# Five attention stages: where the product steps are placed between the heads

## The chip, the core and the metric

The kernel runs on one core of a Trainium2 chip. The metric is the device time of one execution in microseconds (us). In this text PE is the matrix engine, ACT the engine that evaluates functions, DVE the vector engine, POOL the general engine, and SP the queue that issues most transfers. Each engine runs its own instructions in the order in which they were written, and waits on semaphores for the others.

## What is computed

Two transformer blocks follow one another on 256 latent and 256 context tokens of width 1024. The change is in the second block, which has two layers. A layer projects its normed input, lets three kinds of heads attend, and mixes their outputs:

```python
for l in range(DEPTH):                      # DEPTH = 2
    last = l == DEPTH - 1
    ...
    (na_q, na_k, na_v, m_q, m_k, m_v, d_q, d_k, d_v, z, gm) = mixer_inputs(h, *params)
    ...
    o_na = neighbourhood_attend(na_q, na_k, na_v, cna_k, cna_v, na_rpb[l])    # 8 near heads
    o_mla = ... softmax_attend(qb, m_k_all, m_v_all, MLA_SCALE) ...           # 8 latent heads
    o_diff = ... diff_attend(qb, d_k_all, d_v_all, lam, DIFF_SCALE) ...       # 4 differential heads
    x_new = x + gate[:, None] * merge_branches(o_na, o_mla, o_diff, z, gm, w_br[l], w_out[l])
    if not last:                            # the context is attended and merged too
        ...

def merge_branches(...):
    y = (sigmoid(g_na) * ((o_na * silu(z_na)) @ w_br_l[0]) + sigmoid(g_mla) * (...) + sigmoid(g_diff) * (...))
    return y @ w_out_l
```

Everything is float32; a product is made from three passes over operands that are split into a high and a low part.

## The kernel before, in words

**Stages.** In each layer the heads are attended in three stages, and in each of them a stream of unrelated products, the *fill*, is laid between the heads so that PE has work while ACT and DVE do the softmax. `attend_pairs` with r = 0 takes the near heads, its fill is `LatentFill`: ten column tiles of 8 product steps, 80 steps. `attend_pairs` with r = 1 takes the latent heads, and `attend_maps` the differential ones; their fill is `MixFill`: 16 tiles, 96 steps, in four groups of 24 steps. A group has two gate tiles of 8 steps (a product with the layer's input, then a sigmoid on ACT) and two branch tiles of 4 steps (a product with an earlier head's output, then a multiplication with the gate on DVE); the tiles end at steps 8, 16, 20, 24, 32 and so on. One step is three matmuls.

Below, the five stages in which the change alters something are named by kind and layer: **L0** (latent heads, first layer), **M0** (differential heads, first layer), **N1** (near heads), **L1** (latent heads) and **M1** (differential heads), these three in the second layer. The near heads of the first layer get the same numbers before and after. In the first layer a stage has N = 16 units (a pair of heads, or a differential head with its two maps, for one block of 128 queries) and matmuls of 512 columns; in the second layer, which is the last, N = 8 units and 256 columns.

**A unit.** For unit n PE issues in this order: the scores of unit n + 1, the transposes of unit n (`turn`), the value products of unit n - 1, and then the fill steps from the mark of unit n - 1 up to `marks[n]`. Ahead of unit 0 stand the scores of unit 0 after `early` fill steps, and the fill up to step `lead`. The scores of n + 1 wait for the exponentials of unit n (they use the same PSUM banks), `turn(n)` for the normalised or combined probabilities of DVE.

ACT issues for unit n: the roundings of the weight slots up to `fill.lead(start(n))`, the two exponentials of unit n + 1, the copy of the transposed probabilities of unit n, and then, for each fill tile that ends in this unit's share, a rounding of the slot three further on and, for a gate tile, the sigmoid. DVE issues for unit n: the splits of the same slots (line 231, each waits for ACT's rounding of line 221), the row maxima of unit n + 1, its normalisation or combination, and then, for each tile that ends in the share, further splits and, for a branch tile, the multiplication (L3689). `finish`, `subnorm` and `gate` of `attend_maps` close a group of four heads on DVE. So the marks decide not only how much PE does between two heads, but also in which unit ACT and DVE serve a tile.

**What else orders the work.** The fill tiles go through two (`LatentFill`) or three (`MixFill`) PSUM banks in turn, so a tile can start only after the one two or three before it has been read out. Weight slots go round a ring of four: SP loads slot n + 4 when slot n is split, ACT rounds it, and DVE (POOL in `LatentFill`) splits it. In N1 POOL also adds a mask to a bias that SP brings for each unit from memory (L3292, L3273); SP issues it behind the weight loads of that unit.

Lines: marks `fill_marks` L3219; `attend_pairs` L3225 with `early`, `lead` and `marks` at L3237 to L3239; scores L3316, turn L3326, values L3339, exponentials L3383; `LatentFill` L3462, its products L3505; `MixFill` L3574, its products L3655 in `mix_tensor`, its sigmoid L3673; `attend_maps` L3710, scores L3763, turn L3771, values L3782, rows turned L3792, exponentials L3830, copy L3838, maxima L3867, combine L3878 to L3882.

Of the kernel before, what the change touches and what calls it, by code (L numbers as in the profile page):

```python
# [22 lines left out]
KD = D // P  # L23
# [2606 lines left out]
def attention_layer(b, l, out):  # L2630
    last = l == DEPTH - 1
    seg = LAT if last else ALL
    st = ExitStack()
    with st:
        o = b.sb(st, "att_o", [P, 3, BW // P, T])
        with ExitStack() as heads:
            qk = b.sb(heads, "att_qk", [P, 2 * BW // P, T])
            m = {"q": qk[:, 0:BW // P], "k": qk[:, BW // P:], "v": b.sb(heads, "att_v", [P, TT, BW])}
            input_norm(b, l)
            project_heads(b, l, "na", seg, {**m, "z": o[:, 0]})  # L2640
            with ExitStack() as latent:
                at = b.nc.sbuf_base
                n = {"q": qk, "k": b.sb(latent, "mla_k", [P, MLH, T]), "v": m["v"], "z": o[:, 1], "spare": o[:, 2, 0:2]}
                with ExitStack() as ranks:
                    size = QL // P * T
                    c = {"cq": [b.nc.alloc_sbuf_tensor_at(f"mla_cq_{x}_{l}", [P, QL // P, T], F32, offset=at + 4 * size * i)
                                for i, x in enumerate(("hi", "lo"))],
                         "ckv": [b.sb(ranks, f"mla_ckv_{x}", [P, KVL // P, T]) for x in ("hi", "lo")],
                         "kr": o[0:MQK, 2, 2],
                         "rate": b.sb(ranks, "mla_token_rate", [P, 2, TT])}  # L2650
                    with ExitStack() as fill:
                        attend_pairs(b, l, 0, {**m, "z": o[:, 0]}, last, LatentFill(b, fill, l, seg, c, o[:, 1]))
                    project_latent(b, l, seg, n, c)
                with ExitStack() as fill:
                    attend_pairs(b, l, 1, n, last, MixFill(b, fill, l, 0, seg, o))
            project_heads(b, l, "diff", seg, {**m, "z": o[:, 2]})
            with ExitStack() as fill:
                attend_maps(b, l, {**m, "z": o[:, 2]}, last, MixFill(b, fill, l, 1, seg, o))
        merge(b, l, seg, o, out)
# [559 lines left out]
def fill_marks(N, steps, first):  # L3219


    return [first + (steps - first) * n // (N - 1) for n in range(N)]


def attend_pairs(b, l, r, m, last, fill):  # L3225
# [3 lines left out]
    near = r == 0  # L3229
# [4 lines left out]
    N = len(units)  # L3234
    NEAR = 2 * PAIRS if near else 0
    S = fill.steps // N
    early = 0 if near else S // 2  # L3237
    lead = S + S // 2
    marks = fill_marks(N, fill.steps, lead + 2 * S // 3)  # L3239
    OUT, SCORE, TURNED = 0, (4, 5), (6, 7)  # L3240
    st = ExitStack()
    with st:
# [467 lines left out]
def attend_maps(b, l, m, last, fill):  # L3710
# [4 lines left out]
    units = [(gq, h) for gq in range(len(groups)) for h in range(DFH)]  # L3715
    N = len(units)
    S = fill.steps // N
    early, lead = S // 2, S + S // 2
    marks = fill_marks(N, fill.steps, lead + 2 * S // 3)
    SCORE, TURNED, OUT, FLIPPED = (4, 5), 6, 7, 0  # L3720

    def flipped(gq):
# [490 lines left out]
```

How the kernel before makes its waits and increments, by code:

```python
    def load(self, sp, upto):  # L189
        for n in range(self.issued, min(upto + 1, len(self.slots))):
            src, kt, w, _ = self.slots[n]
            if n >= RAW:
                sp.wait_ge(*self.slot_free(n - RAW))
            sp.dma_start(self.slot(n), src.rearrange("(k p) w -> p k w", p=P))\
              .then_inc(self.tick(f"weights_in_{n % RAW}", 16), 16)
            self.issued = n + 1
# [15 lines left out]
    def round_weights(self, act, upto):  # L212
        upto = min(upto, len(self.slots) - 1)
        for n in range(self.next_split["act"], upto + 1):
            if self.slots[n][3]:
                if self.round_nth[n] > RING:
                    name, count = self.split_release[self.round_nth[n] - 1 - RING]
                    act.wait_ge(self.sem(name), count)
                act.wait_ge(*self.weights_in(n))
                act.activation(self.part(self.whi_r, n), self.slot(n), ACT.Copy)\
                    .then_inc(self.tick("weights_rounded"), 1)
        self.next_split["act"] = max(self.next_split["act"], upto + 1)
# [1 line left out]
    def split_weights(self, engine, name, upto):  # L225
        upto = min(upto, len(self.slots) - 1)
        for n in range(self.next_split[name], upto + 1):
            if self.slots[n][3] == name:
                engine.wait_ge(self.sem("weights_rounded"), self.round_nth[n])
                engine.tensor_tensor(self.part(self.wlo_r, n), self.slot(n), self.part(self.whi, n), ALU.subtract)\
                    .then_inc(self.tick(f"weights_split_{name}"), 1)
```

## Time and profile before

| | before |
|---|---|
| median of 3 runs | 2512.25 us (2509.3 to 2512.6) |
| the profiled execution | 2512.38 us |
| its span in the trace | 2510.6 us |
| PE busy | 2382.9 us (95%) |
| DVE, ACT, POOL busy | 63%, 49%, 18% |
| TensorE's mean granted clock | 0.977 of full speed |

The span is what the trace covers; 1.8 us of the profiled execution lie around it. Times in the rows are us from the start of the span. A busy PE is not a PE at its peak, since matmuls are pipelined and overlap; a bracket at the end of a row gives the idle time of its engine before it and the work that ended this.

### The profile page before, as it was taken

Reading aid. Unit: us, or ns where it says so; the run is one execution under the profiler, and the core shown is the slowest. Engines: PE = TensorE matmul, PEld = TensorE weight load, DVE = VectorE, ACT = ScalarE, POOL = GpSimd, SP = SyncE. Lnnn points to the kernel's source line nnn. Section 1 sums busy time; section 2 is a strip of 40 time slices with the busy share of each in tenths; the row PEclk is TensorE's granted clock in tenths of the full one; section 3 lists DMA queues with packets and bytes.
Section 4 is the critical chain, followed back from the end, with each engine's and each line's share of the span. In section 5 each row is a group of like instructions: output and inputs, shape, how many; then the busy total and the mean of one; then the engine's idle time right before and its main releaser. Section 6 shows DMA issues by size and latency. Waiting matters only on the chain. (4 is left out here: it accounts for less than half of the span.)

```text
span 2510.6 us, 35134 instructions
## 1 busy us (share of the span) xinstructions
PE 2382.9 (95%) x13732; PEld 1955.2 (78%) x13732; DVE 1576.4 (63%) x2368; ACT 1219.7 (49%) x2085; POOL 448.8 (18%) x276
## 2 busy tenths in 40 slices
PE   7998899999999999998999999999999989989989
PEld 5776777787888888788998767777767877868778
DVE  5877778868636666787675454643665454564665
ACT  2656535313327434556454355763365244665474
POOL 0000000000007444000003431005111145304210
PEclk9999989999999999999999999999999999999999
DMA  8654425666425332445663231213222234324334
GB/s 317 211 160 148 143 76 158 196 189 186 123 70 153 99 84 76 134 127 159 186 177 108 74 93 53 68 44 97 75 60 76 84 93 107 103 76 115 93 93 126
DMA packets 416076, 302.13 MB, mean 120 GB/s; under 512 B 10210, under 2 KB 389192, under 8 KB 414888
## 3 DMA queue, kind: packets, MB, share of 16 engines
q1 hardware_dynamic: 414800, 299.45, 41.2%
q8 instruction: 110, 1.80, 0.3%
q10 hardware_dynamic: 1112, 0.44, 0.1%
q14 instruction: 54, 0.44, 0.1%
HBM read 298.80 MB, written 1.05 MB: 119 GB/s over the span
## 5 line engine op out<-in xcount | busy, mean ns | idle before, releaser
L221 ACT ACTIVATE weights_hi<-wslots 128x1024 fp32r<-128x1024 f32 (+1 forms) x408 | 427.2, 1051 | 269.5 <-PE psum L284 202.1
L284 PE MATMUL psum<-input_hi,weights_hi 128*128 128x512 f32 (+1 forms) x1424 | 512.3, 360 | 3.8 <-PEq L1031 1.8
L284 PE MATMUL psum<-input_lo,weights_hi 128*128 128x512 f32 (+1 forms) x1424 | 499.3, 351 | 0.0
L284 PE MATMUL psum<-input_hi,weights_lo 128*128 128x512 f32 (+1 forms) x1424 | 498.2, 350 | 0.0
L231 POOL TENSOR_TENSOR weights_lo<-wslots,weights_hi 128x1024 fp32r<-128x1024 f32 (+1 forms) x139 | 333.3, 2406 | 725.8 <-ACT weights_hi L221 725.3
L231 DVE TENSOR_TENSOR weights_lo<-wslots,weights_hi 128x1024 fp32r<-128x1024 f32 x269 | 331.4, 1241 | 159.5 <-ACT weights_hi L221 159.0
L284 PEld LDWEIGHTS psum<-input_hi,weights_hi 128*128 128x128 f32 x1424 | 269.9, 190 | 51.0 <-issue 11.1
L284 PEld LDWEIGHTS psum<-input_lo,weights_hi 128*128 128x128 f32 x1424 | 269.4, 189 | 38.8 <-issue 3.1
L284 PEld LDWEIGHTS psum<-input_hi,weights_lo 128*128 128x128 f32 x1424 | 269.2, 189 | 39.0
L284 PE MATMUL psum<-ffn_hidden_hi,weights_hi 128*128 128x512 f32 (+1 forms) x512 | 173.2, 338 | 0.0
L284 PE MATMUL psum<-ffn_hidden_lo,weights_hi 128*128 128x512 f32 (+1 forms) x512 | 172.5, 337 | 0.0
L284 PE MATMUL psum<-ffn_hidden_hi,weights_lo 128*128 128x512 f32 (+1 forms) x512 | 171.9, 336 | 0.0
L2768 DVE RECIPROCAL head_rstd<-head_rstd 128x512 f32<-128x512 f32 (+1 forms) x32 | 94.4, 2951 | 96.2 <-ACT head_rstd L2760 96.2
L3655 PE MATMUL psum<-input_hi,weights_hi 128*128 128x512 f32 (+1 forms) x384 | 135.7, 353 | 3.8 <-issue 3.8
L3655 PE MATMUL psum<-input_lo,weights_hi 128*128 128x512 f32 (+1 forms) x384 | 130.7, 340 | 0.0
L3655 PE MATMUL psum<-input_hi,weights_lo 128*128 128x512 f32 (+1 forms) x384 | 130.7, 340 | 0.0
L284 PEld LDWEIGHTS psum<-ffn_hidden_hi,weights_hi 128*128 128x128 f32 x512 | 96.8, 189 | 13.4 <-issue 2.8
L284 PEld LDWEIGHTS psum<-ffn_hidden_hi,weights_lo 128*128 128x128 f32 x512 | 96.5, 189 | 10.4
L284 PEld LDWEIGHTS psum<-ffn_hidden_lo,weights_hi 128*128 128x128 f32 x512 | 96.2, 188 | 10.3 <-issue 0.2
L1279 ACT ACTIVATE ffn_hidden<-psum 128x512 f32<-128x512 f32 (+1 forms) x64 | 31.4, 490 | 121.7 <-PE psum L284 111.4
L2262 DVE SCALAR_TENSOR_TENSOR ssd_conv<-psum,cols,ssd_conv 128x508 f32<-128x508 f32 (+3 forms) x128 | 87.3, 682 | 4.6
L3655 PEld LDWEIGHTS psum<-input_hi,weights_hi 128*128 128x128 f32 x384 | 73.8, 192 | 16.3 <-issue 8.5
(521 smaller groups left out, 4896.1 us busy)
## 6 DMA issues: line engine op xcount, KB each, us to landing
wslots<-w_in SPq DMA_DIRECT2D x132, 512.0 KB, 3.9
wslots<-ffn_w SPq DMA_DIRECT2D x128, 512.0 KB, 4.6
wslots<-ssd_w_in SPq DMA_DIRECT2D x49, 512.0 KB, 4.0
h<-w_ada SPq DMA_DIRECT2D x32, 512.0 KB, 4.3
wslots<-ada_w SPq DMA_DIRECT2D x32, 512.0 KB, 4.7
wslots<-gla_w_in SPq DMA_DIRECT2D x25, 512.0 KB, 4.8
input_raw<-ada_w SPq DMA_DIRECT2D x24, 512.0 KB, 4.0
ada_slab<-ada_w SPq DMA_DIRECT2D x24, 512.0 KB, 3.9
```

Source lines behind the costliest of these rows:

```text
L221: act.activation(self.part(self.whi_r, n), self.slot(n), ACT.Copy)\
L231: engine.tensor_tensor(self.part(self.wlo_r, n), self.slot(n), self.part(self.whi, n), ALU.subtract)\
L284: ins = pe.matmul(out_of(self.bank(g)), l, r, start=first and i == 0, stop=last and i == len(pairs) - 1, skip_group_check=not (first and l ...
L1279: act.activation(hid[:, j % NH, :], b.bank(g)[:, a:e], ACT.Relu).then_inc(b.reads_out(g), 1)
L2262: ins = dve.scalar_tensor_tensor(dst[:, :, o], src[:, :, i], tap(k), dst[:, :, o], ALU.mult, ALU.add)
L2768: dve.reciprocal(r, r).then_inc(b.tick("dve_step"), 1)
L3655: ins = pe.matmul(b.bank(g)[:, a:e], w, u, start=x == 0, stop=x == len(pairs) - 1, skip_group_check=True)
```

## The change

Only the numbers that place the fill steps are changed: how many steps stand ahead of the scores of the first unit (`early`), ahead of those of the second (`lead`), and at which step each unit's share ends (`marks`). No instruction is added or taken away.

```diff
@@ attend_pairs
     S = fill.steps // N
-    early = 0 if near else S // 2
-    lead = S + S // 2
-    marks = fill_marks(N, fill.steps, lead + 2 * S // 3)
+    early = 0 if near else S // 3 if last else S // 2
+    lead = S + (2 if last and not near else S // 2)
+    marks = fill_marks(N, fill.steps, S + S // 2 + (0 if last else 3))
@@ attend_maps
     S = fill.steps // N
-    early, lead = S // 2, S + S // 2
-    marks = fill_marks(N, fill.steps, lead + 2 * S // 3)
+    early, lead = S // 2, min(S + S // 2, 2 * KD)
+    marks = [min(S * n + S + S // 2, fill.steps) for n in range(N)]
```

With the numbers put in (KD is 8):

| stage | early | lead | marks before | marks after |
|---|---|---|---|---|
| L0 | 3, 3 | 9, 9 | 13, 18, 24, 29, ... 90, 96 | 12, 17, 23, 28, ... 90, 96 |
| M0 | 3, 3 | 9, 9 | 13, 18, 24, 29, ... 84, 90, 96 | 9, 15, 21, 27, ... 87, 93, 96 |
| N1 | 0, 0 | 15, 15 | 21, 29, 37, 46, 54, 63, 71, 80 | 15, 24, 33, 42, 52, 61, 70, 80 |
| L1 | 6, 4 | 18, 14 | 26, 36, 46, 56, 66, 76, 86, 96 | 18, 29, 40, 51, 62, 73, 84, 96 |
| M1 | 6, 6 | 18, 16 | 26, 36, 46, 56, 66, 76, 86, 96 | 18, 30, 42, 54, 66, 78, 90, 96 |

The last unit of `attend_maps` stops half way (`middle`): at step 93 before and 94 after in M0, at 91 and 93 in M1.

## Rows read from the trace of the kernel before

**Rows 1.** Windows of the five stages: span, busy time per engine, granted clock, DMA.
```profile
core 0: us, PE busy (x) PEld busy (x) DVE busy (x) ACT busy (x) POOL busy (x), PEclk, DMA share, GB/s
1590.01:1704.82 114.81, 114.71 (x643) 86.44 (x640) 57.19 (x147) 73.97 (x138) 7.13 (x3) 1.00 0.25 68
1805.33:1920.47 115.14, 109.79 (x537) 80.19 (x537) 78.57 (x167) 74.79 (x130) 13.03 (x8) 1.00 0.23 65
2113.60:2187.41 73.81, 69.08 (x493) 54.53 (x492) 35.21 (x86) 41.86 (x78) 33.74 (x27) 0.95 0.36 102
2218.86:2292.86 74.00, 68.30 (x516) 55.95 (x514) 38.78 (x83) 53.71 (x86) 6.83 (x3) 0.93 0.36 96
2368.63:2449.40 80.77, 66.90 (x451) 56.46 (x449) 53.04 (x99) 53.47 (x82) 8.59 (x8) 0.92 0.36 98
```

**Rows 2.** Timeline of PE in M1: start, duration, line, tiles, [idle before <- releaser].
```profile
2377.96 0.36 PE L3655 MATMUL psum<-mix_o_hi,weights_hi 128*128 128x256 f32 x1 [2.15 <-issue]
...
2385.40 0.39 PE L3655 MATMUL psum<-mix_o_hi,weights_hi 128*128 128x256 f32 x1 [2.76 <-ACT mix_gate L3673]
...
2395.19 1.13 PE L3763 MATMUL psum<-att_qk 64*128 64x512 f32 x4
...
2397.55 0.37 PE L3655 MATMUL psum<-input_hi,weights_hi 128*128 128x256 f32 x1
...
2401.14 1.13 PE L3763 MATMUL psum<-att_qk 64*128 64x512 f32 x4
...
2433.51 0.66 PE L3771 MATMUL psum<-ident,prob 128*128 128x128 f32 x4 [2.47 <-DVE prob L3882]
...
2444.77 0.55 PE L3655 MATMUL psum<-input_hi,weights_hi 128*128 128x256 f32 x1 [3.77 <-issue]
```

**Rows 3.** Timeline of ACT in M1.
```profile
2382.96 0.20 ACT L3830 ACTIVATION_READ_ACCUMULATOR prob<-psum,row_top 128x1 f32 x1
...
2393.53 0.20 ACT L3830 ACTIVATION_READ_ACCUMULATOR prob<-psum,row_top 128x1 f32 x1
...
2408.21 0.60 ACT L3838 ACTIVATE probT<-psum 128x512 f32<-128x512 f32 x1
2408.69 1.06 ACT L221 ACTIVATE weights_hi<-wslots 128x1024 fp32r<-128x1024 f32 x1
2409.77 1.28 ACT L3673 ACT_TABLE_LOAD   x1
2411.07 0.38 ACT L3673 ACTIVATE mix_gate<-psum 128x256 f32<-128x256 f32 x1
...
2431.69 0.20 ACT L3830 ACTIVATION_READ_ACCUMULATOR prob<-psum,row_top 128x1 f32 x1
```

**Rows 4.** Timeline of DVE in M1.
```profile
2376.64 2.35 DVE L231 TENSOR_TENSOR weights_lo<-wslots,weights_hi 128x1024 fp32r<-128x1024 f32 x2
2380.33 1.29 DVE L3867 TENSOR_REDUCE row_top<-psum 128x1 f32<-128x512 f32 x2 [1.34 <-PE psum L3763]
...
2442.78 1.23 DVE L231 TENSOR_TENSOR weights_lo<-wslots,weights_hi 128x1024 fp32r<-128x1024 f32 x1
2443.92 0.75 DVE L3689 TENSOR_TENSOR mix_tmp<-psum,mix_gate 128x256 f32<-128x256 f32 x2
```

**Rows 5.** Timeline of PE in L1.
```profile
2228.20 0.36 PE L3655 MATMUL psum<-mix_o_hi,weights_hi 128*128 128x256 f32 x1 [1.76 <-issue]
...
2238.04 0.58 PE L3655 MATMUL psum<-mix_o_hi,weights_hi 128*128 128x256 f32 x1 [3.94 <-ACT mix_gate L3673]
```

**Rows 6.** Timeline of PE in N1.
```profile
2127.64 0.58 PE L3505 MATMUL psum<-input_hi,weights_hi 128*128 128x256 f32 x1 [4.73 <-DVE mla_cq_lo L3554]
```

**Rows 7.** Timeline of POOL in N1.
```profile
2129.11 1.41 POOL L3292 TENSOR_TENSOR h<-h,na_mask 128x256 f32<-128x256 f32 x2 [8.50 <-DMA h<-na_bias]
```

**Rows 8.** Timeline of PE in L0 and in M0: the scores of unit 2.
```profile
1603.50 1.88 PE L3316 MATMUL psum<-mla_k,att_qk 96*128 96x512 f32 x4
...
1818.42 1.70 PE L3763 MATMUL psum<-att_qk 64*128 64x512 f32 x4 [0.83 <-ACT prob L3830]
```

**Rows 9.** Window after PE's long wait in N1 (columns as in rows 1).
```profile
2126.87:2133.69 6.82, 6.05 (x22) 4.33 (x23) 1.41 (x3) 2.73 (x5) 4.58 (x4) 0.50 0.09 27
```

## The prediction

> **What bounds the kernel now.** I read the stages' windows first [rows 1]. The five stages that the change touches take 458.5 us of the 2510.6 us span; everything else keeps its instructions and its order. The reader is to see that PE is the engine that is full (99.9% in L0, 95% in M0), and that it is emptiest where the units are fewest: 4.7 us idle in N1, 5.7 in L1, 13.9 in M1. The fourth-last column adds a second loss: the granted clock is 0.95, 0.93 and 0.92 there, so 73.8 x 0.05 = 3.7, 5.2 and 6.5 us of these stages went to the lower level of 1.2 GHz. The change moves no work off PE. So all it can win is waits and low clock: at most 0.1 in L0, 5.4 in M0, 8.4 in N1, 10.9 in L1 and 20.4 in M1, and what it loses is new waits.
>
> Then the waits themselves, in PE's timeline. In L1 and M1 PE stops twice before unit 1 is through: at step 16, for the weights of the first branch tile, whose split is queued on DVE behind the probabilities of unit 0 (1.76 and 2.15 us), and at step 20, for a PSUM bank that is freed by the first sigmoid, which ACT makes only after the exponentials of unit 1 (3.94 and 2.76 us) [rows 2, 5]. In N1 it is the same pattern at step 16: a bank that DVE frees after unit 1's normalisation, 4.73 us [rows 6]. All three come from a first share that reaches past a tile which the same unit has still to serve. M1 has more: 2.47 us before the last unit's transposes and 3.77 us before the next stage's first tile [rows 2].
>
> Last I followed ACT and DVE in M1. Call E(n) the end of unit n's second exponential. E1 is 2383.16, E2 2393.73, E7 2431.89 [rows 3]. From E2 to E7 a unit takes 38.16 / 5 = 7.63 us. PE needs only 2.36 us for scores, transposes and values (2395.19 to 2397.55) and 3.59 for ten steps (to 2401.14), together 5.95 [rows 2]. So in M1 the loop ACT, DVE, ACT sets the pace, not PE: copy 0.60, table load 1.28, sigmoid 0.38, rounding 1.06 [rows 3], split 1.2, maxima 1.3 [rows 4], exponentials.
>
> **The change part by part.** Every edit is a placement; no transfer, wait or instruction is added. SP's loads are issued by ring and not by marks, except in N1, where POOL's and SP's order per unit shifts (below).
>
> *M1.* (a) Scores of unit 1 leave PE after step 16 instead of 18, so they no longer queue behind the late weights. Before, unit 1's maxima began at 2380.33 after a wait for PE of 1.34; after, DVE reaches them when its two splits end, 2376.64 + 2.35 = 2378.99 [rows 4]. Gain 1.3. (b) Unit 0's share ends at 18 and holds tiles 0 and 1 instead of 0 to 3. One rounding, one split (1.2) and two multiplications (0.75) [rows 4] leave the stretch E1 to E2: gain 2.0. (c) Shares of 12 steps are half a group: two gate tiles fall into units 0, 2, 4, 6, none into 1, 3, 5. A unit with two gates costs, by the durations above, 0.60 + 1.28 + 2 x 0.38 + 2 x 1.06 + 1.2 + 1.55 (maxima and scaling) + 1.45 = 9.0, less some 0.3 that neighbouring instructions overlap. A unit without one costs DVE's combination 1.55, two multiplications 0.75, a split 1.2, maxima 1.55 and exponentials 1.45 = 6.5. Unit 5 has the square root of `subnorm`, about 8.2. Units 1 to 5: 6.6 + 8.6 + 6.6 + 8.9 + 8.2 = 38.9 against 38.16, a loss of 0.8. PE's share is 2.36 + 12 x 0.36 = 6.7 and hides in it. (d) The end. Before, from E7 to the next stage's first tile 12.9 us pass (2431.89 to 2444.77). That tile waits for the bank of tile 15, whose multiplication stands behind a split (1.23) and tile 14's (0.4) after `subnorm` [rows 4]. After, `middle` is 93, so tile 14 and its split are served ahead of `finish`: these 1.6 us go, and 0.5 more because the last value products need not follow a stretch at half clock: gain 2.1. Sum -1.3 - 2.0 + 0.8 - 2.1 = -4.6, between -7 (c is free) and -2 (only the end).
>
> *L1.* `lead` 14 and a first share up to 18 put steps 16 and 20 behind the scores of unit 1 and of unit 2. Of the 10.9 us, the two waits (5.7) and the low clock behind them (5.2) go. New: scores of unit 2 have only four steps and one set of transposes ahead of them, about 2.4 us, against some 3.9 from scores to exponentials, a wait of 1.4; the scores of unit 3 1.3, because unit 0's two gates are on the way to E2; two small ones in unit 3, 0.5; `early` of 4 makes scores 0 wait 0.3 for ACT's last key copies; and at the end E7 comes by the same chain as in M1 about 1.9 after PE has done its 84 steps, with 1.7 of low clock behind it. What is late next is that chain, no longer a bank. I add 0.8 for overlaps that I can't place: 10.9 - 7.9 = -3.0, between -6 and 0.
>
> *N1.* The first share ends at 15, inside tile 1, and tile 2 is taken up one unit later, when its bank has long been free. 8.4 go. PE now goes straight from the transposes of unit 0 to the scores of unit 2 and waits for E1, 2.4. Then comes the bias: unit 2's lands at 2129.11 whatever PE does, and POOL's two masks take 1.41 [rows 7], so E2 is 2134, and scores 3 wait 2.1. Every later unit has the loop landing, mask, POOL's split, SP's load, next bias; I put 1.1 at the end and 1.3 in between. 8.4 - 6.9 = -1.5, between -4 and +1 (unit 1 now holds two of POOL's splits, which hold back the bias of unit 4 by one split).
>
> *M0.* Here the cover goes. Unit 0 has no steps left between its transposes and the scores of unit 2, which already wait 0.83 for the exponentials [rows 8]; its four steps (2.9 us) come later, so that the wait is 3.7. The shares of 6 against 5 and 6 fit the 24-step group, so that three of the short waits (0.45 to 0.87) shrink, but `subnorm`'s rows arrive 1.1 late in two groups. Sum +2.0, between 0 and +3.
>
> *L0.* One step fewer ahead of unit 2's scores, which come just in time now [rows 8]. PE is full there, so a lost step (0.72) isn't made good: +0.6, between 0 and +0.7.
>
> **Sum.** -4.6 - 3.0 - 1.5 + 2.0 + 0.6 = -6.5. The profiled execution took 2512.38, so 2505.9; it stands 0.13 above the median of 2512.25, which gives 2505.7.
>
> One rule of the skill speaks to (c). In M1 the sigmoid starts 0.02 us after the table load's 1.28 us have ended, and this load starts 0.02 after the rounding [rows 3]. The Trainium skill, "ScalarE: Activation LUTs", section "What ACT_TABLE_LOAD costs", adds a drain of about 1.38 us to each switch. Pairing the gates spares four loads in M1 (15 become 11); by the row that is 5.1 us of ACT, already in (c), and by the page it would be 10.6, which would bring 2500.4 by an estimate. The rows leave no room for that drain, and I go by them.
>
> **The rivals.** (A) *The waits only move.* Each front wait is replaced by a wait for exponentials, each unit's pace in L1 and N1 is then set by the ACT-DVE chain or the bias, and their gains vanish; M0 keeps its full +3. Then -4.6 + 3 + 0.6 = -1: 2511. For it: in M1 before the chain already was slower than PE. Against it: in L1 PE has more work per unit (latent scores are dearer) and had no waits after unit 1.
>
> (B) *Low clock, slower than before.* After 4.73 us of waiting PE got half clock for 6.8 us [rows 9]. The change makes a wait of 3.7 in M0, where the clock was 1.00 [rows 1], and leaves two of 2 us and more in N1 and two in L1. If each were followed by 6.8 us at half clock with PE as the late engine, each would cost 3.4: 5 x 3.4 = 17, less the 1.7 already in. That turns -6.5 into +9; three of them decide it, +2 and more. I take 2518. Against it: in M1 and the fronts ACT's chain is later than PE, so a slow PE hides there.
>
> (C) *More is won*: M0 loses nothing, since the later units catch up, and M1 reaches its bound: -6.5 - 2 - 2.5 = -11: 2501. The drain of the table load would end near here as well; I give that alone 3%.
>
> **How the numbers follow.** My forecast 0.50, A 0.28, B 0.08, C 0.14. A measurement of this kernel can tell about 0.2% from no change, here 5.0 us, so faster means under 2507.2. Of the forecast's half, whose own range is 2502 to 2509, four fifths lie below that; with C 0.55 is faster. A and the rest of the forecast are the same, 0.36; B and the tail of A are slower, 0.09. The range of 2500 to 2514 holds the forecast, A with its bounds of +3 and most of C, and leaves B out.
>
> **What would show it.** Right: no wait of PE at steps 16 and 20 in L1 and M1, nor on `mla_cq_lo` in N1; waits for the exponentials in their place, of 1 to 2.5 us; M0 with a wait of about 3.7 before unit 2's scores; table loads in M1 down by four; M1 about 76 us long, L1 71, N1 72, M0 117, L0 115.4. Wrong: a clock under 0.97 in M0, waits of PE for ACT or DVE in the middle units of L1, or POOL's masks later than PE's scores in more than units 2 to 4 of N1.

## The result, and the profile after

The changed kernel takes 2495.35 us, median of 4 runs (2491.5 to 2500.1), beside 2512.43 for the kernel before (4 runs) on the same chip. The medians alone give a ratio of 0.9932; the ratio on record over the runs is 0.9937, with a 95% interval of 0.9922 to 0.9952. The change wins 17.1 us (12 to 20 by the interval). I had forecast 2505.7, a gain of 6.5, in a range from 2500 to 2514. The direction was right; the gain is two and a half times as large and lies outside the range.

The windows of the five stages come first, as in [rows 1]: window, its length, busy times, granted clock, DMA. The profiled execution of the changed kernel took 2491.51 us:

```profile
1584.69:1700.20 115.51, 114.98 (x643) 86.53 (x640) 57.49 (x147) 73.91 (x138) 7.14 (x3) 1.00 0.25 67
1800.70:1914.51 113.81, 110.17 (x537) 81.61 (x537) 77.36 (x167) 77.20 (x132) 12.99 (x8) 0.97 0.24 65
2107.64:2178.04 70.40, 68.14 (x493) 54.16 (x493) 35.74 (x86) 42.58 (x80) 33.40 (x27) 0.98 0.38 107
2208.84:2276.93 68.09, 64.91 (x515) 53.43 (x512) 38.41 (x83) 50.97 (x84) 7.17 (x3) 1.00 0.39 106
2352.43:2428.13 75.70, 64.83 (x450) 55.18 (x449) 53.21 (x99) 47.91 (x78) 8.68 (x8) 0.93 0.38 104
```

A second execution of the same kernel (experiment e10 below, 2502.33 us) gives three of them so:

```profile
1811.55:1925.24 113.69, 110.05 (x538) 81.39 (x537) 77.39 (x167) 77.27 (x132) 13.01 (x8) 0.97 0.24 65
2119.87:2191.74 71.87, 69.61 (x493) 54.84 (x492) 35.65 (x86) 42.71 (x80) 33.42 (x27) 0.95 0.37 105
...
2367.21:2440.24 73.03, 62.25 (x451) 51.95 (x449) 53.21 (x99) 47.73 (x78) 8.68 (x8) 0.98 0.39 108
```

Against the lengths of [rows 1]:

| stage | before | after | second execution | forecast change | measured change |
|---|---|---|---|---|---|
| L0 | 114.81 | 115.51 | 115.52 | +0.6 | +0.7 |
| M0 | 115.14 | 113.81 | 113.69 | +2.0 | -1.3, -1.5 |
| N1 | 73.81 | 70.40 | 71.87 | -1.5 | -3.4, -1.9 |
| L1 | 74.00 | 68.09 | 67.77 | -3.0 | -5.9, -6.2 |
| M1 | 80.77 | 75.70 | 73.03 | -4.6 | -5.1, -7.7 |
| sum | 458.53 | 443.51 | 441.88 | -6.5 | -15.0, -16.7 |

So the gain lies where the change was made, and the three stages M0, N1 and L1 hold most of what I missed. The stretches between the stages are as before: 100.50 us from L0 to M0 (100.51 before), 193.13 from M0 to N1 (193.13); the two later ones differ by up to 0.7 us, and the one from N1 to L1 differs by 1.1 between the two executions of the changed kernel as well. What lies ahead of the stages differs from execution to execution by more than I had thought: L0 began at 1590.01 before, at 1584.69 in the first profile after and at 1595.54 in the second, with the same code ahead of it. That is nearly all of the 10.8 us between these two executions, and it is why the stage's windows, not the whole time, tell the parts apart.

**M0, the stage with the wrong sign.** PE's timeline in the changed kernel has the wait that I forecast, before the scores of unit 2, and the lower clock behind it (the last row is a window, with clock 0.50):

```profile
1813.80 2.65 PE L3763 MATMUL psum<-att_qk 64*128 64x512 f32 x4 [3.64 <-ACT prob L3830]
```
```profile
1813.64:1820.47 6.83, 6.67 (x20) 4.80 (x21) 4.08 (x8) 5.53 (x9) 0.00 (x0) 0.50 0.33 82
```

And yet the stage is shorter. PE's waits over the whole stage, as the view of waits sums them (us in total, times, longest), first before, then after:

```profile
PE psum L3771 <- DVE prob L3882: 3.9, 6, 1.3
PE psum L3763 <- ACT prob L3830: 0.8, 1, 0.8
PE psum L3792 <- DVE diff_rows L3899: 0.4, 1, 0.4
```
```profile
PE psum L3763 <- ACT prob L3830: 3.6, 1, 3.6
```

Behind the one wait at the front PE does not stop again. The scores of unit 4, before and after:

```profile
1833.60 1.21 PE L3763 MATMUL psum<-att_qk 64*128 64x512 f32 x4
```
```profile
1830.71 1.13 PE L3763 MATMUL psum<-att_qk 64*128 64x512 f32 x4
```

Before, they start 28.27 us after the start of the stage, with 24 steps done, and 86.87 us remain; after, they start at 30.0 with 21 steps done, and 83.8 remain. Three steps are 2.1 us (three matmuls each, 0.23 apart). So the front lost 3.8 us, and the rest won 5.2.

Why the later waits went shows in ACT's timeline. E(n) is, as in the prediction, the end of the second exponential of unit n. Before, E1, E2, E6 and E7 (the READ_ACCUMULATOR rows), what ACT does from E6 to E7, and the split and the maxima on DVE that follow it:

```profile
1818.75 0.20 ACT L3830 ACTIVATION_READ_ACCUMULATOR prob<-psum,row_top 128x1 f32 x1
...
1826.09 0.20 ACT L3830 ACTIVATION_READ_ACCUMULATOR prob<-psum,row_top 128x1 f32 x1
...
1852.58 0.20 ACT L3830 ACTIVATION_READ_ACCUMULATOR prob<-psum,row_top 128x1 f32 x1
...
1853.28 1.28 ACT L3633 ACT_TABLE_LOAD   x1
...
1854.89 1.28 ACT L3673 ACT_TABLE_LOAD   x1
1856.19 0.60 ACT L3673 ACTIVATE mix_gate<-psum 128x512 f32<-128x512 f32 x1
1856.68 1.05 ACT L221 ACTIVATE weights_hi<-wslots 128x1024 fp32r<-128x1024 f32 x1
1857.76 1.23 DVE L231 TENSOR_TENSOR weights_lo<-wslots,weights_hi 128x1024 fp32r<-128x1024 f32 x1 [1.95 <-ACT weights_hi L221]
1858.91 1.28 DVE L3867 TENSOR_REDUCE row_top<-psum 128x1 f32<-128x512 f32 x2
...
1861.53 0.20 ACT L3830 ACTIVATION_READ_ACCUMULATOR prob<-psum,row_top 128x1 f32 x1
```

After, the same four ends, and the stretch from E6 to E7:

```profile
1814.12 0.20 ACT L3830 ACTIVATION_READ_ACCUMULATOR prob<-psum,row_top 128x1 f32 x1
...
1821.46 0.20 ACT L3830 ACTIVATION_READ_ACCUMULATOR prob<-psum,row_top 128x1 f32 x1
...
1849.21 0.20 ACT L3830 ACTIVATION_READ_ACCUMULATOR prob<-psum,row_top 128x1 f32 x1
...
1849.92 1.28 ACT L3633 ACT_TABLE_LOAD   x1
...
1851.53 1.28 ACT L3830 ACT_TABLE_LOAD   x1
1852.37 1.28 DVE L3867 TENSOR_REDUCE row_top<-psum 128x1 f32<-128x512 f32 x2
...
1854.99 0.20 ACT L3830 ACTIVATION_READ_ACCUMULATOR prob<-psum,row_top 128x1 f32 x1
```

Counted from the start of the stage, E1 is 13.62 before and 13.62 after, E2 20.96 and 20.96: up to there PE's wait and its slow clock move nothing, because ACT and DVE are the late ones. At unit 3 they do, DVE waits for PE's scores:

```profile
1825.12 1.29 DVE L3867 TENSOR_REDUCE row_top<-psum 128x1 f32<-128x512 f32 x2 [1.89 <-PE psum L3763]
```

Still, from E2 to E7 it is 35.44 before and 33.53 after. The stretch from E(n) to E(n + 1) holds the tiles of unit n - 1's share (line 3838 and what follows it in the order of ACT). Before, the gate tile that ends at step 40 fell into unit 5, the unit that also closes a group with a square root (L3633): two table loads, a sigmoid and a rounding in a row, and then the split that waits for the rounding, 8.95 us from E6 to E7. After, unit 5 (steps 34 to 39) has no tile's end, and the same stretch takes 5.78, less than the 6.75 that PE needs from scores to scores there. The tile went to unit 6; from E7 to E15 the stage needs 46.19 before and 46.98 after. The same pair of gate and square root stands once more before, in unit 13: from E14 to E15 it is 7.78 before and 4.60 after, again 3.2 us less.

**L1, N1 and M1.** The waits of PE that the view shows in L1, and then the one in N1:

```profile
2220.97 1.99 PE L3316 MATMUL psum<-mla_k,att_qk 96*128 96x512 f32 x4 [1.05 <-ACT prob L3383]
...
2229.81 1.98 PE L3316 MATMUL psum<-mla_k,att_qk 96*128 96x512 f32 x4 [0.87 <-ACT prob L3383]
...
2261.44 0.39 PE L3655 MATMUL psum<-input_hi,weights_hi 128*128 128x256 f32 x1 [1.17 <-ACT att_o L3673]
```
```profile
2118.84 1.83 PE L3316 MATMUL psum<-att_qk 64*128 64x512 f32 x4 [2.26 <-ACT prob L3383]
```

The waits of 1.76 and 3.94 us in L1 [rows 5] and of 4.73 in N1 [rows 6] are gone. In M1 the wait at step 20 is gone and 0.51 us is left of the 2.15 at step 16. The wait for unit 1's exponentials stands in their place; those of `turn(7)` and of the next stage's first tile are shorter (2.47 and 3.77 before):

```profile
2364.98 1.70 PE L3763 MATMUL psum<-att_qk 64*128 64x512 f32 x4 [2.32 <-ACT prob L3830]
...
2413.51 0.66 PE L3771 MATMUL psum<-ident,prob 128*128 128x128 f32 x4 [1.78 <-DVE prob L3882]
...
2422.26 0.56 PE L3655 MATMUL psum<-input_hi,weights_hi 128*128 128x256 f32 x1 [3.30 <-issue]
```

The table loads of M1, by line (count, busy us and mean ns): those for gates fall from 7 to 5, those back to the exponential from 6 to 4. First before, then after:

```profile
L3673 ACT ACT_TABLE_LOAD x7 | 9.0, 1283 | 0.1
L3830 ACT ACT_TABLE_LOAD x6 | 7.7, 1283 | 0.1
```
```profile
L3673 ACT ACT_TABLE_LOAD x5 | 6.4, 1283 | 0.1
L3830 ACT ACT_TABLE_LOAD x4 | 5.1, 1283 | 0.1
```

### The profile page after: what moved, and what is told of

The parts are those of the page before. It is cut to its first block and busy times, and to the rows that moved or that the text cites. A ratio compares the mean times of both kernels' runs of the same rounds, so it can differ in the third digit from the quotient of the medians.

```text
span 2489.7 us, 35130 instructions
## 1 busy us (share of the span) xinstructions
PE 2373.0 (95%) x13732; PEld 1951.4 (78%) x13732; DVE 1576.9 (63%) x2368; ACT 1213.1 (49%) x2081; POOL 448.5 (18%) x276
## 3 DMA queue, kind: packets, MB, share of 16 engines
HBM read 298.80 MB, written 1.05 MB: 120 GB/s over the span
## 5 line engine op out<-in xcount | busy, mean ns | idle before, releaser
L284 PEld LDWEIGHTS psum<-input_hi,weights_hi 128*128 128x128 f32 x1424 | 269.4, 189 | 50.2 <-issue 10.8
```

The source lines that it names most:

```text
L284: ins = pe.matmul(out_of(self.bank(g)), l, r, start=first and i == 0, stop=last and i == len(pairs) - 1, skip_group_check=not (first and l ...
```

## The experiments

The stages lie far apart, so one kernel can carry an edit in several of them; each is read from its own window. Diffs are against the changed kernel. After the first profile there were three theories of M0: that the even shares of six steps win (PE's waits came from the shares of five), that the early first mark wins, and, from e5 on, that the chain of ACT and DVE sets the length and the marks decide which unit serves which tile (chain theory). Where no count of executions is given, the stages are those of one profiled execution.

**e1: the differential heads alone.**
```diff
-    early = 0 if near else S // 3 if last else S // 2
-    lead = S + (2 if last and not near else S // 2)
-    marks = fill_marks(N, fill.steps, S + S // 2 + (0 if last else 3))
+    early = 0 if near else S // 2
+    lead = S + S // 2
+    marks = fill_marks(N, fill.steps, lead + 2 * S // 3)
```


> The changed kernel with attend_pairs as it was before: only the differential heads (M0, M1) are changed. Theory of separate stages: each stage keeps the length that its own marks give, so M0 113.8 us and M1 75.7 as in the changed kernel, L0 114.8, N1 73.8 and L1 74.0 as before; together 6.4 us under the kernel before, about 2506. Rival, that stages hand delays on to one another (weights loaded late, slots taken): M0 or M1 differs from these lengths by more than 1 us, or the stretches between the stages do.

Measured: 2505.42 us against 2513.9, ratio 0.9971 (0.9958 to 0.9984), a gain of 8.5. L0 115.0, M0 114.1, N1 72.4, L1 74.5, M1 74.4, together 8.1 under [rows 1]. The stages are separate, with two differences that go with the clock: N1 is 1.4 under its window before, at a clock of 0.98 instead of 0.95, and M1 is 1.35 under the 75.7 of the changed kernel, more than the 1 us that I had allowed. In M1 E1 to E7 are the same to 0.01 us; only the end is shorter, 14.89 us instead of 16.25, with 3.4 us at half clock in it instead of 6.8.

**e2: M0 with even shares after the late first mark, M1 with shares of eleven steps, L0 as before.**
```diff
 (attend_pairs)
+    if r and not last:
+        marks = fill_marks(N, fill.steps, 13)
 (attend_maps)
+    if last:
+        marks = [18, 29, 40, 51, 62, 73, 84, 96]
+    else:
+        marks = [13 + 6 * n for n in range(14)] + [94, 96]
```


> The changed kernel with three edits. M0: marks 13, 19, 25, ... 91, 94, 96, so the first mark of before with even shares of six steps. Theory of even shares (a unit with five steps is shorter on PE than ACT and DVE need, and part of these waits is hidden inside the grouped rows of scores): the wait of 3.6 us before the scores of unit 2 shrinks to 0.8 and the 3.4 us of low clock behind it go, M0 113.8 - 2.8 - 3.4 = 107.6, up to 109.5 if the two short shares at the end cost something. Rival (what M0 won comes from its early first mark): M0 about 115, as before. L0: marks from 13 as before, so 114.8 us instead of 115.5. M1: marks 18, 29, 40, 51, 62, 73, 84, 96, so first mark and lead as changed, but shares of eleven steps that pair no gates. Theory of paired gates (fewer table loads shorten the chain of ACT): table loads 15 instead of 11 and M1 longer by 1 to 4 us; rival (pairing wins nothing, as the prediction had it): M1 within 1 us of 75.7.

Measured: 2501.62 us, ratio 0.9956 (0.9939 to 0.9973). M0 takes 115.16: the theory of even shares falls, its 107.6 to 109.5 are far off. The early first mark would have fitted. From E1 to E4 the loop is 7.34 us each time, more than the 6.74 that PE needs for a unit of six steps, and from E6 to E7 it is 8.95 as before, since step 40 falls into unit 5 again. L0 is 114.80, so L0's loss comes from its marks, which lie one step lower at the front (12, 17, 23, ...). M1 takes 77.56, within what paired gates expected, but not by their mechanism: shares of eleven still pair the gates in units 0 and 2, and ACT has 12 table loads, one more than after the change and not the 15 that I had expected. The loss has a place, the stretch from E6 to E7 on ACT:

```profile
2408.70 0.20 ACT L3836 ACTIVATION_READ_ACCUMULATOR prob<-psum,row_top 128x1 f32 x1
...
2409.40 1.28 ACT L3635 ACT_TABLE_LOAD   x1
...
2411.01 1.28 ACT L3675 ACT_TABLE_LOAD   x1
2412.30 0.38 ACT L3675 ACTIVATE mix_gate<-psum 128x256 f32<-128x256 f32 x1
...
2419.65 0.20 ACT L3836 ACTIVATION_READ_ACCUMULATOR prob<-psum,row_top 128x1 f32 x1
```

Unit 5 has a gate (step 64) beside the square root, and the loop takes 10.95 us instead of the 8.01 of the changed kernel. It is the same pattern as in M0 before. The turn ahead of it is 1.1 shorter, so E7 comes 1.8 later.

**e3: M0 early but uneven; N1 with the first mark alone.**
```diff
 (attend_pairs)
+    if near and last:
+        marks = [15] + fill_marks(N, fill.steps, 21)[1:]
 (attend_maps)
+    if not last:
+        marks = [9] + fill_marks(N, fill.steps, 13)[1:]
```


> The changed kernel with two edits. M0: marks 9, 18, 24, 29, 35, ... 96, so the early first mark with the alternating shares of before. Theory of even shares: the waits of before come back behind the same front wait (3.6 us and 3.4 of low clock), M0 119 to 121 us. Rival (the early first mark wins): M0 about 114. N1: marks 15, 29, 37, 46, ... 80, so the first mark of the changed kernel and the others of before. Theory that N1's gain is the first mark alone: 70.4 us, within 0.7. Rival, that the shares must be evenly spread as well (unit 1 then has fourteen steps and reaches past two tiles): a wait for a bank of 2 to 5 us comes back and N1 takes 72 to 75.

Measured: 2506.43 us in one execution. M0 117.89: an early first mark without the rest loses 2.8 us against before, so neither half of M0's change wins alone. This run prices the front directly, since it has the marks of before from unit 1 on: PE reaches the scores of unit 4 with 24 steps done, as before, but 32.3 us after the start instead of 28.3, so the wait and the low clock behind it cost 4.0 us there, and the waits that follow gave 1.3 back. N1 took 72.41, outside the 0.7 that I had allowed for the first mark alone and inside what its rival expected; but the rival's wait for a bank is 0.2 us, not 2 to 5, and the granted clock is 0.95. With the changed kernel's marks N1 took 71.49 to 71.87 at this clock in five executions, and 73.81 with those of before. So most of N1's gain, 1.4, is the first mark, and the spread of the others is worth 0.5 to 0.9.

**e4: M0 with shares of seven and five, L1 and M1 with the lead of 18.**
```diff
 (attend_pairs)
+    if r and last:
+        lead = 18
 (attend_maps)
+    if last:
+        lead = 18
+    else:
+        marks = [9 + 6 * n + n % 2 for n in range(15)] + [96]
```


> The changed kernel with three edits. M0: marks 9, 16, 21, 28, 33, ... so shares of seven and five steps by turns. Theory of even shares (five steps do not cover the chain of ACT and DVE in the units that see 512 keys): each share of five among units 2 to 8 is followed by waits of about 1 us and PE can't win them back in the shares of seven, M0 117 to 119 us. Rival (the mean of six is what counts, or the first mark): M0 113.8, within 0.7. L1: lead 18 instead of 14, so no steps are left between the transposes of unit 0 and the scores of unit 2. By the prediction's part on L1 the wait for the weights at step 16 (1.8 us) comes back ahead of the scores of unit 1, and the scores of unit 2 wait longer: L1 70 to 72 us; if the lead has no part in it, 68.1. M1: lead 18 instead of 16. By the prediction's term (a) 1.3 us longer, 77.0; if the lead has no part in it, 75.7.

Measured: 2504.65 us in one execution. M0 117.50, within what even shares expected, but e2 has refuted that theory. The chain explains it as well: unit 1 ends a gate now (E2 to E3 takes 8.71 us, after the change 6.29) and step 40 falls into unit 5 (E6 to E7 8.95). PE reaches the scores of unit 4 as in the changed kernel (30.1); the 3.6 us are lost behind it, where three waits for DVE are back. L1 69.68: the wait for the weights at step 16 is back with 1.19 us, and that before the scores of unit 2 is 1.54 instead of 1.05. So the lead is worth 1.6 us in L1, a little less than expected (70 to 72 us). M1 74.12, not longer. E1 came 1.1 us later (14.17 after the start instead of 13.07), as term (a) of the prediction says, and E7 60.57 instead of 59.46; what hides this in the length is the end of the stage, 13.55 us here and 16.24 in the first profile after, with a clock of 0.98 for the stage against 0.93. With equal clock (13.55 in e10) the lead wins its 1.1.

**e5: one step moved in M0; L1 with the marks of before; M1 with the first mark alone.**
```diff
 (attend_pairs)
+    if r and last:
+        marks = fill_marks(N, fill.steps, 26)
 (attend_maps)
+    if last:
+        marks = [18, 36, 46, 56, 66, 76, 86, 96]
+    else:
+        marks = [9] + [16 + 6 * n for n in range(14)] + [96]
```


> The changed kernel with three edits. M0: marks 9, 16, 22, 28, ... 94, 96, so one step more in unit 1 and even shares of six after it; the gate tiles that end at steps 16, 40, 64 and 88 now fall into units 1, 5, 9 and 13, beside another gate and beside the square root and the rows of a closed group, instead of into units 2, 6, 10 and 14. Chain theory (the loop from exponentials to exponentials over ACT and DVE sets M0's length, and it is short where gate units alternate with free ones): the end of unit 3's exponentials comes 1 us or more later after the start than in the changed kernel (27.3 us), waits of PE for DVE come back in units 5 to 9, and M0 is 115.3 to 117 us. Theory of even shares: 113.5 to 114.2. L1: marks of before (26, 36, 46, ...) with the early of 4 and the lead of 14 of the changed kernel. By the prediction the wait at step 20 for the bank behind the first sigmoid stays (3.5 to 4 us and low clock) and L1 takes 71 to 74; if lead and early alone carry the gain, 68. M1: marks 18, 36, 46, ... 96, so the first mark of the change and the shares of before after it. If the first mark carries M1's gain, 75 within 0.8; if the pairing of gates does, 76.5 to 78.

Measured: 2508.86 us in one execution. M0 115.21, 0.1 under what the chain theory expected, above the 113.5 to 114.2 of even shares, and 1.4 longer than with the changed marks: one step moved takes away the whole gain. E3 comes 29.55 us after the start, 2.3 later than after the change (27.25), because unit 1 now ends a gate, and from E6 to E7 it is 8.95 again. PE waits again behind its front wait of 3.6:

```profile
PE psum L3777 <- DVE prob L3888: 1.2, 2, 0.7
```

L1 takes 70.75, with the wait behind the first sigmoid:

```profile
PE psum L3657 <- ACT mix_gate L3675: 3.6, 1, 3.6
```

I had expected 71 to 74. So of L1's 5.9 us the lead and `early` bring 3.2, and the marks (18, 29, ... instead of 26, 36, ...) the other 2.7. M1 takes 79.40, longer than both theories allowed: E7 is at 60.67, 1.2 later than after the change, and the end takes 18.73 us, with 10.2 us of it at half clock, so part of this is the clock. The first mark alone does not carry M1's gain.

**e6: M0's front wait parted in two, L0 as before.**
```diff
 (attend_pairs)
+    if r and not last:
+        marks = fill_marks(N, fill.steps, 13)
 (attend_maps)
+    if not last:
+        marks[0] = 11
```


> The changed kernel with two edits. M0: first mark 11 instead of 9, all others as changed, so that two steps move from unit 1 to unit 0 and the wait of 3.6 us is parted in two of about 2.2, each before the scores of units 2 and 3. Chain theory: the first two loops (exponentials of units 1 and 2 at 13.6 and 21.0 us after the start) don't move; the third, which waited for a late PE in the changed kernel, ends up to 2 us sooner, and M0 takes 111.5 to 113. Theory that PE's waits themselves are the price: the two waits add up to 0.7 us more than the one, so M0 114 to 114.6, or 111 if no low clock follows them. L0: marks of before from 13, 114.8 us instead of 115.5. The rest as changed, so in all 1 to 3 us under the changed kernel if the chain theory holds.

Measured: 2494.28 us, ratio 0.9921 (0.9905 to 0.9938). M0 112.08 and L0 114.81, both as the chain theory said. But the wait was not parted in two: PE waits 2.24 us before the scores of unit 2 and not for the exponentials before those of unit 3, and half clock lasts 3.4 us instead of 6.8. So the rival's 114 to 114.6, which counted two waits of 2.2, was not put to the test. E2 stays at 20.96; E3 comes at 25.27, 2.0 sooner than after the change. PE reaches the scores of unit 4 at 28.28 instead of 30.00, with 21 steps done in both, and from there both kernels need 83.8 us. The price of the front wait reaches the end of the stage in full.

**e7 and e8: the gates without their own table, with M0's late and early marks.** Both put the exponential in the place of the sigmoid; e7 also has M0's marks of before. A gate behind a square root still needs a load.
```diff
-        act.activation(sig[...], b.bank(g)[:, a:e], ACT.Sigmoid)
+        act.activation(sig[...], b.bank(g)[:, a:e], ACT.Exp)
 (attend_maps, e7 only)
+    if not last:
+        marks = fill_marks(N, fill.steps, 13)
```


> The changed kernel with M0's marks of before (13, 18, 24, 29, ...) and with the exponential in place of the sigmoid of the gates in all fill tiles of the latent and differential stages, so no table loads for gates; the output differs in the gates by this. It is to be compared with the next run, which has the early marks. Chain theory: without the load of 1.28 us the loop of a gate unit falls from 7.34 us to about 6.1, under the 6.7 us that PE needs for a unit of six steps; PE sets the length of M0 then, and the late first mark wins: 107.5 to 110 us. Theory of even shares: waits in the shares of five stay, about 113.

> The changed kernel with the exponential in place of the sigmoid as in the run before, and M0's marks as changed (9, 15, 21, ...). Chain theory: PE sets the length now, so the wait of 3.6 us before the scores of unit 2 and the low clock behind it (0 to 3.4 us) are paid in full: M0 is 2 to 5 us longer than in the run before, 110.5 to 113.8; the sign of the change turns. Theory of even shares: M0 shorter than in the run before, by 1 us or more. In M1 eleven loads fall to about five, by the loads' 1.28 us each 4 to 6 us of its chain: 69 to 72 us. If gates carried a drain beyond the load, the loop of a gate unit would fall by more than 1.4 us.

Measured: M0 112.53 with the late marks (e7) and 112.80 with the early ones (e8); the whole 2490.25 and 2487.94 us in one execution each. I had expected 107.5 to 110 in e7 and 2 to 5 us more in e8. The two differ by 0.3 us, no more than M0 differs between three executions with the changed marks (113.69 to 114.12 in e10, the first profile and e1), so no sign is shown. In e8 the loop with a gate, from E1 to E2, on ACT:

```profile
1820.07 0.20 ACT L3830 ACTIVATION_READ_ACCUMULATOR prob<-psum,row_top 128x1 f32 x1
...
1820.63 0.60 ACT L3673 ACTIVATE mix_gate<-psum 128x512 f32<-128x512 f32 x1
...
1825.98 0.20 ACT L3830 ACTIVATION_READ_ACCUMULATOR prob<-psum,row_top 128x1 f32 x1
```

It takes 5.91 us instead of 7.34, and from the scores of unit 3 to those of unit 7 PE sets the pace, with scores every 6.75 us:

```profile
1842.38 1.13 PE L3763 MATMUL psum<-att_qk 64*128 64x512 f32 x4
...
1849.12 1.13 PE L3763 MATMUL psum<-att_qk 64*128 64x512 f32 x4
```

PE keeps this pace in the changed kernel, too, and from the scores of unit 4 e8 needs the same 83.8 us. Its M0 is 1.0 shorter only because PE gets there at 29.0 instead of 30.0, with 3.4 us at half clock behind the front wait instead of 6.8. With the marks of before the loads do count: e7's M0 is 2.6 under that of the kernel before. There the chain still sets the pace in some turns, 7.35 us where unit 2's share holds two branch tiles, and 8.96 with step 40 in unit 5. That turn is as long as with the sigmoid because the load at the gate stays: the square root ahead of it has changed the table. So what theory and test agree on is this: the chain sets M0's length in the kernel before, and PE sets it from unit 4 on in the changed one. I had taken the table loads for the whole of the long loops, and the changed kernel for one in which the chain is late. M1 takes 70.2 and 71.3, as expected.

**e9 and e10: e6 and the changed kernel again, side by side.** The edit of e9 is that of e6; e10 has none.

> The kernel with M0's first mark at 11 and L0's marks of before a second time, beside the changed kernel on the same chip. By the stages it should be 2.4 us under the changed kernel (M0 1.7, L0 0.7): M0 111.8 to 112.8, L0 114.8. N1, L1 and M1 have the changed kernel's instructions, so they show how far the same stage differs between executions: N1 70 to 72, M1 73 to 75.7, and the difference goes with the time at the lower clock. Rival: M0's 112.09 was a lucky execution, and its length comes back to 113.8.

> The changed kernel itself on the same chip as the run before. If the stages tell the whole gain, its median lies 13 to 17 us under that of the kernel before, and its profile shows L0 115.5, M0 113.8, N1 70 to 72, L1 67.7 to 68.4, M1 73 to 75.7. If the part of the first measurement that lay ahead of the stages (the first of them began 5.2 us earlier than in the kernel before) belonged to the change, that stage begins near 1440 us again; if it was chance, between 1444 and 1449.

Measured: e9 2496.49 us, ratio 0.9933 (0.9919 to 0.9946); e10 2494.29 us, ratio 0.9932 (0.9919 to 0.9946), again 17.1 under the kernel before (2511.37). M0 is 112.09 and L0 114.81 in e9 to a hundredth as in e6, 2.3 under the changed kernel in e10 (2.4 under its first profile), and the lucky execution is ruled out; in the whole time this drowns in what differs ahead of the stages, and no version can be called better than the changed kernel. The near stage of layer 0, ahead of L0 and not changed, began at 1439.86 in the first profile after and at 1449.88 in e10 (1445.02 before). I had put chance at 1444 to 1449; with the same code on both sides of 1445 it is not the change.

Over all of them one number divides M0: from E6 to E7 it is 8.95 or 8.96 us in the kernel before and in e2, e3, e4, e5 and e7, where step 40 lies in unit 5, and 5.78 or 5.79 in the changed kernel, e1, e6, e8, e9 and e10, where it does not. The same holds behind the later square roots, of units 9 and 13: a turn takes 7.78 or 7.79 us where a gate lies in such a unit and 4.60 or 4.61 where none does. What this means for PE shows at the scores of unit 4:

| kernel | they start, us after the stage's start | steps done | from there to the end |
|---|---|---|---|
| before | 28.27 | 24 | 86.87 |
| e2 | 28.27 | 25 | 86.89 |
| e3 | 32.32 | 24 | 85.6 |
| e4 | 30.07 | 21 | 87.4 |
| e5 | 30.65 | 22 | 84.56 |
| e7 | 26.98 | 24 | 85.55 |
| changed, e1, e10 | 30.00, 30.32, 29.88 | 21 | 83.8 in all three |
| e6, e9 | 28.28, 28.29 | 21 | 83.8 in both |
| e8 | 28.99 | 21 | 83.8 |

With the changed marks from unit 1 on PE has no wait from there to the end, and the stage's length differs only by when PE gets there.

## Why the prediction was right or wrong

**L0.** Right: +0.6 forecast, +0.7 measured twice: PE, which had no wait over 0.1 us before, now waits 0.27 and 0.26 us for the exponentials ahead of the scores of units 2 and 3. e2, e6 and e9 take it back with the old marks.

**M0: the later units, mis-sized.** The wait of about 3.7 us before the scores of unit 2 came (3.64), and rival B's low clock behind it, too (0.50 for 6.83 us), which my sum had left out. Together they cost 3.8 us by the scores of unit 4, forecast 2.9, and PE had no wait left behind them in which to make that good. The step that failed is the next one: "three of the short waits (0.45 to 0.87) shrink", less `subnorm`'s late rows, 0.9 won in the sum. Measured: 5.2 won, since all of PE's waits behind the scores of unit 2 went. Two readings misled me. First, PE's 109.79 busy us held waits: matmuls overlap, and when the second half of a set of scores is held, the first half's time covers the waiting. The scores of unit 2 in [rows 8] last 1.70 us, the same four last 1.13 when nothing holds them. By an estimate from the windows, 110.17 us busy after less half of the 6.67 at half clock, PE's own work is 106.8, so some 3.0 of the 109.79 were waits, and "at most 5.4 in M0" was 3 too small a bound, though no run came near it. Second, I did not list which unit serves which tile. The shares of six steps from 9 put a gate into every second unit and none beside the square root in units 5, 9 and 13, so that no turn of the chain holds PE up.

**N1: two of three costs never came.** The wait for E1 was forecast at 2.4 and is 2.26. The bias of unit 2 I took to land "whatever PE does"; POOL's mask for it began 14.25 us after the start of the stage (2121.89) instead of 15.51, E2 came at 19.3 instead of the 20.4 that I had worked out, and PE reached the scores of unit 3 0.9 us after it. The 2.4 for later units and the end did not come either: PE reaches each set of scores 0.9 to 4.1 us after the exponentials that it needs. Forecast 6.9 of costs, measured 2.3 and the clock: N1 takes 69.6 to 71.9 us in nine executions with these marks, and the difference goes with how long half clock follows the same wait. "8.4 go" failed in the other direction: it held 3.7 for the low clock, and this came back in six of the nine executions. With 6.8 us of it, as before, N1 takes 71.5 to 71.9 against 73.8, a gain of 1.9 to 2.3; the 3.4 of the first profile holds luck with the clock, and that 1.9 lies near the forecast 1.5 is luck, too, two errors that cancel.

**L1: the end that was not late.** The two waits left, and those in their place are 1.05 and 0.87, forecast 1.4 and 1.3. The terms that were mis-sized are the rest: 3.6 for the end (1.9 and a stretch of low clock), 0.5 in unit 3, 0.3 for the `early` of 4 and 0.8 for what I could not place, 5.2 in all. None of these is in the trace; only a wait of 1.17 for a bank. PE comes to `turn(7)` (2269.48) 2.5 us after E7 (2267.00), not before it. I had carried M1's chain over to a stage in which PE has more to do per unit; the argument against it stood in the prediction, under rival A. The starting 10.9 was too high as well: of the 10.24 us at half clock PE was busy in 8.29 only, so the clock cost 4.1 and not 5.2. By this count 0.6 to 0.8 us of L1 stays unexplained.

**M1: right in (a) and (b), and 0.8 too pessimistic in (c), 0.8 too hopeful in (d).** By E(n) from the start of the stage: (a) E1 14.53 to 13.07, 1.5 won against 1.3 forecast; (b) E1 to E2 10.57 to 8.35, 2.2 against 2.0; (c) E2 to E7 38.16 to 38.04, nothing lost against 0.8; (d) the end, 17.51 before and 13.6 to 16.2 after, 2.1 forecast, and this last is the part that differs with the clock: with 6.8 us at half clock in it, as before, it takes 16.2, so the placement wins 1.3, and the 2.7 more in e10 are the clock. On (c), e2 shows what I had not seen: shares of eleven put a gate into unit 5, and E7 comes 1.8 us later.

**The table load.** In M0 the loop of a gate unit falls by 1.43 us when its load goes (7.34 to 5.91), 0.15 over the load's 1.28. The Trainium skill, "ScalarE: Activation LUTs", section "What ACT_TABLE_LOAD costs", counts 2.66 per switch with its drain; no run here shows the drain on this path, as the prediction held. (The prediction's estimate by that figure should read 2500.2, which is 5.5 less than 2505.7.)

**The rivals.** A (the waits only move, 2511) is refuted: PE's waits in N1 and L1 fell from 10.4 to 5.4 us. B's low clock came in M0, N1 and M1, and PE paid for it in M0, by up to 2 us in N1 and by up to 2.7 at M1's end; it hid in M1's front, where E7 is at 59.46 to 59.48 with 3.4 or 6.8 us of it. C (2501) was nearest, and too small; its "M0 loses nothing, since the later units catch up" is what came in M0, and I gave it 0.14.

Not settled: why the part ahead of the stages differs by up to 10 us between executions, what decides how long half clock lasts, and whether M0 could come nearer to PE's 106.8. (The granted clock is the third-last column of [rows 1], not the fourth-last.)

## What to carry to other kernels

Before a wait of the fullest engine is priced, sum its waits over the whole stage, not only at the place that changes. One wait of 3.6 us was paid in full here, and the stage still got shorter, because the small waits behind it had gone. If the engine has no wait left from some point on, compare kernels by when it gets there; unmoved E1 and E2 did not make the wait free. Where a loop passes through two other engines, write down for each turn which side tasks fall into it, and keep two heavy ones apart; one step more or less in a share can undo a gain. A busy time over overlapping instructions can hold waits, so compare the length of a group with the same group unhindered before a bound is taken from it.

## What the runs showed of the hardware

The same wait of 2.3 us in N1 was followed by no stretch at 1.2 GHz (e2, e7, e8: 69.6 to 70.1 us), by one of 3.4 us (the changed kernel's first profile: 70.4) or by one of 6.8 (e4, e5, e6, e9, and the changed kernel itself in e10: 71.5 to 71.9). Two windows of N1 with the same marks, from e2 and e4:

```profile
2113.47:2183.56 70.09, 67.35 (x493) 53.17 (x492) 35.25 (x86) 42.51 (x80) 33.19 (x27) 1.00 0.38 107
```
```profile
2118.01:2189.86 71.85, 69.59 (x493) 54.82 (x492) 35.63 (x86) 42.83 (x80) 33.39 (x27) 0.95 0.37 105
```

The Trainium skill, "TensorE: Matmul & The Clock Gate", "Part 1: The HAM clock gate (the "warmup" mystery)", says that the number of matmuls at the lower clock at a kernel's start differs from run to run of the same kernel. These windows, and the two executions of the changed kernel, show such a difference in the middle of a kernel. So this stage, left with one such wait, has a spread of some 2 us, and a forecast of it needs both ends.
